# Row transposes of the second norm and of retention's q and k by DMA in place of TensorE

### What is the reference?

```python
u = _rmsnorm(h, norm1_w) * (1.0 + sc1) + sh1
q, k, v, og, cb, cc, cx, ga, gb = jnp.split(u @ w_in, split_points, axis=-1)
qh = _rotary(q.reshape(B, S, 4, 128), positions)
kh = _rotary(k.reshape(B, S, 4, 128), positions) * 128 ** -0.5
ret = _head_groupnorm(_retention(qh, kh, v.reshape(B, S, 4, 256)), ret_gn_w)
y_ret = (jax.nn.silu(og) * ret) @ w_ret_out
y_conv = (cb * _causal_conv(cc * cx, conv_w)) @ w_conv_out
h = h + g1 * ((sigmoid(ga) * y_ret + sigmoid(gb) * y_conv) @ w_o)
u2 = _rmsnorm(h, norm2_w) * (1.0 + sc2) + sh2          # the second norm
h = h + g2 * (jnp.square(jax.nn.relu(u2 @ w_ff1)) @ w_ff2)
return _rmsnorm(h, final_norm_w)
```

### What was edited?

The DMA turns q and k of every retention tile (one transpose of 128 x 1024) and every scaled row tile of the second norm (two transposes of 128 x 512, one to each half of the channels), straight into the transposed buffers. TensorE's transposes and ScalarE's copy of q and k go. ScalarE and VectorE now apply the second norm's scale and shift in place in X. The transposes are issued from SyncE's queue, in order with its loads and stores. The MLP's relu rows move to the buffer of row tiles 0 and 10, and the parts of groups 2 and 3 that were left over are scaled later in the first MLP product.

```diff
@@ SyncE
+                def qk_turn(t):
+                    p2 = t % 2
+                    w.wait_ge(s_rp, 6 * t + 6)
+                    if t >= 2:
+                        w.wait_ge(qt[p2], 16 * (t // 2))
+                        w.wait_ge(s_ro, 2 * (t - 2) + 2)
+                        w.wait_ge(s_rC, t - 1)
+                    sp.dma_start_transpose(out=qkT[p2].rearrange("p (k m) -> p k m", k=8), in_=qk_b[p2]).then_inc(qt[p2], 16)
                 w.wait_ge(s_y1y, 32)
+                qk_turn(0)
+                qk_turn(1)
                 for t in range(14):
+                    qk_turn(t + 2)
                     w.wait_ge(s_xs, 2 * t + 2)
...
+                def o_turn(t):
+                    w.wait_ge(s_y2g, 8 * (t // 4) + 8)
+                    w.wait_ge(s_osc, t + 1)
+                    for h in range(2):
+                        sp.dma_start_transpose(out=X[:, 4 * h:4 * h + 4, t * 128:(t + 1) * 128], in_=o_xs(t)[:, h, :]).then_inc(ot[t // 4], 16)
                 for t in range(16):
                     o_store(t)
+                    if t >= 2 and t % 2 == 0:
+                        o_turn(t - 2)
+                        o_turn(t - 1)
...
-                w.wait_ge(s_osc, 15)
+                o_turn(14)
+                o_turn(15)
@@ TensorE
-                def r_b(t):
...
-                    for h in range(4):
-                        pe.transpose(ptb[6][:, h * 128:(h + 1) * 128], qh_b[p2][:, h * 128:(h + 1) * 128], ident[:, :])
...
                 def r_c(t):
                     p2 = t % 2
-                    w.wait_ge(s_qk, t + 1)
+                    w.wait_ge(qt[p2], 16 * (t // 2 + 1))
...
-                def o_tpart(g, kp):
...
-                    for kk in range(2):
-                        for ti in range(4):
-                            w.wait_ge(s_osc, 4 * g + ti + 1)
-                            i = pe.transpose(ptb[b][:, kk * 512 + ti * 128:kk * 512 + (ti + 1) * 128],
-                                             blk(o_xs(4 * g + ti), 2 * kp + kk), ident[:, :])
@@ ScalarE
-                    act.copy(out=qkT[t % 2], in_=ptb[6]).then_inc(s_qk, 1)
...
                 def o_tpart(g, kp):
-                    w.wait_ge(s_oT, 4 * g + kp + 1)
+                    w.wait_ge(ot[g], 128)
                     w.wait_ge(s_vm, 32)
-                    for kk in range(2):
-                        k = 2 * kp + kk
-                        u_evict(6, kk, X[:, k, g * 512:(g + 1) * 512], k, 16, 24, s_oaT)
+                    for k in (2 * kp, 2 * kp + 1):
+                        u = X[:, k, g * 512:(g + 1) * 512]
+                        act.activation(out=u, in_=u, func=AF.Identity, scale=mT[:, 16 + k:17 + k], bias=mT[:, 24 + k:25 + k]).then_inc(s_oaT, 1)
...
-                            w.wait_ge(s_osc, 14)
-                            w.wait_ge(hs[3], 32)
-                        act.activation(out=scr[6][:, (g % 2) * 512:(g % 2 + 1) * 512], in_=pa[g % 6], func=AF.Relu).then_inc(s_rl, 1)
-                        if g % 2 == 1 and mb == 0 and n_pend < len(PEND):
+                            w.wait_ge(s_osc, 11)
+                            w.wait_ge(hs[0], 32)
+                        act.activation(out=scr[3][:, (g % 2) * 512:(g % 2 + 1) * 512], in_=pa[g % 6], func=AF.Relu).then_inc(s_rl, 1)
+                        if g >= 24 and g % 4 == 3 and mb == 0 and n_pend < len(PEND):
@@ GpSimd
-                            w.wait_ge(s_oT, 16 if g else 1)
+                            w.wait_ge(ot[3 if g else 0], 128)
```

More of the change, by code:

```diff
@@ L189, in build_program @@
         s_rq, s_rv, s_rr, s_rp = sem("r_qk_mm"), sem("r_v_mm"), sem("r_rot"), sem("r_pool")
-        s_va, s_rB, s_qk, s_rC, s_P = sem("r_v_act"), sem("r_qk_T"), sem("r_qkT"), sem("r_score"), sem("r_masked")
+        s_va, s_rC, s_P = sem("r_v_act"), sem("r_score"), sem("r_masked")
+        qt = [sem("qk_turned%d" % i) for i in range(2)]
         s_rd, s_ro, s_on = sem("r_d_mm"), sem("r_o_mm"), sem("r_o_act")
@@ L198, in build_program @@
         s_om, s_osq, s_ovr, s_ors, s_osc = sem("o_mm"), sem("o_squared"), sem("o_var"), sem("o_rstd"), sem("o_scaled")
-        s_oT, s_oaT, s_ovT = sem("o_transposed"), sem("o_u_act"), sem("o_u_dve")
+        ot = [sem("o_turned%d" % i) for i in range(4)]
+        s_oaT, s_ovT = sem("o_u_act"), sem("o_u_dve")
         ol = [sem("o_landed%d" % i) for i in range(10)]
@@ L301, in build_program @@
         qkT = [scr[2][:, 0:512].bitcast(BF16), scr[2][:, 512:1024].bitcast(BF16)]
+        qk_b = [scr[3][:, 0:512].bitcast(BF16), scr[3][:, 512:1024].bitcast(BF16)]
         qh_b = [scr[3][:, 0:256].bitcast(BF16), scr[3][:, 512:768].bitcast(BF16)]
@@ L347, in build_program @@
         f_banks = (6, 7, 4, 5, 0, 1, 2, 3)
-        PEND = [(q // 4, q % 4) for q in range(10, 16)]
+        PEND = [(q // 4, q % 4) for q in range(8, 16)]
         def hid(f, c0, c1):
@@ L355, in out_buf @@
         def out_buf(i):
-            return 3 + (i % 8) % 3
+            return 4 + (i % 8) % 3
         def out_uses(i):
@@ L487, in sp_program @@
                 for o in range(3):
-                    w.wait_ge(ys[o], 16 * sum(out_buf(i) == 3 + o for i in range(15)))
+                    w.wait_ge(ys[o], 16 * sum(out_buf(i) == 4 + o for i in range(15)))
             def pe_program(pe):
@@ L837, in pe_program @@
                         og(1)
-                    r_b(i)
                     if nx:
@@ L881, in row_mm @@
                         i.then_inc(s_rm, 1)
-                def o_tpart(g, kp):
[L884 to L890, removed]
-                    for kk in range(2):
-                        for ti in range(4):
-                            w.wait_ge(s_osc, 4 * g + ti + 1)
-                            i = pe.transpose(ptb[b][:, kk * 512 + ti * 128:kk * 512 + (ti + 1) * 128],
-                                             blk(o_xs(4 * g + ti), 2 * kp + kk), ident[:, :])
-                    i.then_inc(s_oT, 1)
                 def o_step(t):
@@ L905, in o_step @@
                         i.then_inc(s_om, 1)
-                    if t >= 6:
-                        o_tpart((t - 6) // 4, (t - 6) % 4)
                 for tb in range(4):
@@ L926, in pe_program @@
                     o_step(t)
-                n_pend = 0
                 for mb in range(2):
@@ L946, in pe_program @@
                         m.then_inc(s_f1, 1)
-                        if g % 2 == 1 and mb == 0 and n_pend < len(PEND):
-                            o_tpart(*PEND[n_pend])
-                            n_pend += 1
                     for fg in range(4):
@@ L955, in pe_program @@
                                 if mb == 0:
-                                    w.wait_ge(s_oaT, 16) if tt == 0 else w.wait_ge(s_ovT, 16)
+                                    w.wait_ge(s_m1, 32)
+                                    w.wait_ge(s_ye, 2)
                                 else:
@@ L1203, in o_step @@
                     act.activation(out=o_xs(t), in_=halves(ob[t % 10]), func=AF.Square, accum_out=ss[:, 32 + t:33 + t]).then_inc(s_osq, 1)
-                    if t >= 6 and (t - 6) % 2 == 0:
+                    if 6 <= t < 14 and t % 2 == 0:
                         o_tpart((t - 6) // 4, (t - 6) % 4)
@@ L1271, in act_program @@
                             w.wait_ge(s_fy, 2 * i + 2)
-                            act.dma_start(out=y_out[i * 128:(i + 1) * 128, :], in_=scr[o][:, :]).then_inc(ys[o - 3], 16)
+                            act.dma_start(out=y_out[i * 128:(i + 1) * 128, :], in_=scr[o][:, :]).then_inc(ys[o - 4], 16)
             def dve_program(dve):
@@ L1596, in o_tpart @@
                 def o_tpart(g, kp):
[L1597 to L1600, removed]
+                    w.wait_ge(ot[g], 128)
+                    w.wait_ge(s_vm, 32)
+                    for k in (2 * kp, 2 * kp + 1):
+                        u = X[:, k, g * 512:(g + 1) * 512]
+                        dve.tensor_scalar(out=u, in0=u, scalar1=mT[:, 16 + k:17 + k], scalar2=mT[:, 24 + k:25 + k], op0=ALU.mult,
+                                          op1=ALU.add).then_inc(s_ovT, 1)
                 def o_step(t, b):
@@ L1610, in o_step @@
                         o_scale(t - 2)
-                    if t >= 6 and (t - 6) % 2:
+                    if 6 <= t < 14 and t % 2:
                         o_tpart((t - 6) // 4, (t - 6) % 4)
@@ L1674, in dve_program @@
                         if out_uses(i):
-                            w.wait_ge(ys[o - 3], 16 * out_uses(i))
+                            w.wait_ge(ys[o - 4], 16 * out_uses(i))
                         else:
@@ L1859, in pool_program @@
                         f, tb2 = g // 2, g % 2
-                        r = scr[6][:, tb2 * 512:(tb2 + 1) * 512]
+                        r = scr[3][:, tb2 * 512:(tb2 + 1) * 512]
                         w.wait_ge(s_rl, i + 1)
```

### What does the profiler show before the change?

One profiled execution on the slowest core, in us unless ns is written; L12 is line 12 of the kernel. 1 busy time (PEld: TensorE's weight loads), 2 busy tenths in 40 slices (PEclk: granted clock), 3 DMA queues, 4 the chain that ended last, 5 costly groups with the idle time before them and its releaser, 6 DMA issues.

```text
span 1282.9 us, 18232 instructions; the slowest of 8 cores (1279.0 to 1282.9 us)
## 1 busy us (share of the span) xinstructions
PE 1208.5 (94%) x6121; PEld 577.2 (45%) x6240; DVE 514.7 (40%) x966; ACT 412.5 (32%) x715; POOL 484.3 (38%) x501
## 2 busy tenths in 40 slices
PE   2579999999999999998999999999999999999997
PEld 0244544444344455554444444544444444444444
DVE  5556567776222267776126333510001450000145
ACT  1364543222111146666422222443310123331012
POOL 1368000100100079997643222366630236662012
PEclk8779999999999999999999999999999999999999
DMA  9949900965934321116851223996455459846223
GB/s 171 215 127 213 163 13 1 132 93 72 125 43 63 44 48 26 34 26 83 141 129 36 99 99 94 191 165 92 67 76 89 108 145 177 129 66 97 42 99 124
DMA packets 100940, 126.93 MB, mean 99 GB/s; under 512 B 19440, under 2 KB 83952, under 8 KB 100848
## 3 DMA queue, kind: packets, MB, share of 16 engines
q0 software_dynamic: 67632, 70.26, 39.6%
q1 hardware_dynamic: 30912, 47.36, 12.2%
q10 hardware_dynamic: 2304, 8.13, 1.6%
HBM read 175.54 MB, written 16.78 MB: 150 GB/s over the span
## 4 chain that ended last, share of the span: by engine, by line
PE 88%; DMA 4%; DVE 3%; issue 2%; ACT 1%; POOL 1%; DVEq 0%; POOLq 0%; SPq 0%; ACTq 0%
PE PS L495 84%; DMA ring<-w_in 3%; DMA X<-x_pre 1%; PE PS L794 1%; PE PS L894 1%; PE PS L795 1%; PE PS L783 1%; PE PS L564 0%; ACT Z L1006 0%; PE PS L528 0%; PE PS L759 0%; PE PS L770 0%; PE PS L756 0%; POOL ring L1716 0%; DVE Z L1329 0%
## 5 line engine op out<-in xcount | busy, mean ns | idle before, releaser
L495 PE MATMUL PS<-X,ring 128*128 128x512 bf16 x2500 | 563.5, 380 | 8.1 <-ACT scr L1147 4.4
L495 PEld LDWEIGHTS PS<-X,ring 128*128 128x128 bf16 x2560 | 249.3, 98 | 304.3 <-issue 8.4
L495 PE MATMUL PS<-ring,Z 128*128 128x512 bf16 (+1 forms) x893 | 202.7, 379 | 5.5 <-ACT Z L1006 3.2
L495 PEld LDWEIGHTS PS<-ring,Z 128*128 128x128 bf16 x912 | 89.2, 99 | 108.9 <-issue 10.3
L1668 DVE TENSOR_TENSOR AR<-PS,G_t 128x512 f32<-128x512 f32 x16 | 11.1, 691 | 294.9 <-PE PS L495 294.9
L495 PE MATMUL PS<-Y,ring 128*128 128x512 bf16 x502 | 121.5, 385 | 5.7 <-DVE Y L1472 2.8
L1243 ACT ACTIVATE scr<-PS 128x512 f32<-128x512 f32 x128 | 76.3, 597 | 140.7 <-PE PS L495 135.4
L495 PE MATMUL PS<-ring,X 128*128 128x512 bf16 x496 | 114.7, 379 | 1.1
L495 PE MATMUL PS<-ring,Y 128*128 128x512 bf16 (+1 forms) x519 | 113.2, 373 | 0.5
L1866 POOL TENSOR_TENSOR Z<-scr 128x512 bf16<-128x512 f32 x64 | 66.9, 1048 | 38.3 <-ACT scr L1243 38.2
L1866 POOL TENSOR_TENSOR Y<-scr 128x512 bf16<-128x512 f32 x64 | 66.6, 1041 | 36.9 <-ACT scr L1243 36.7
(11 more groups left out here) (182 smaller groups left out, 1305.8 us busy)
## 6 DMA issues: line engine op xcount, KB each, us to landing
ring<-w_ff POOLq DMA_DIRECT2D x32, 1024.0 KB, 10.0
ring<-w_in POOLq DMA_DIRECT2D x17, 1024.0 KB, 22.2
ring<-w_ada POOLq DMA_DIRECT2D x12, 1024.0 KB, 13.4
scr<-x_main SPq DMA_DIRECT2D x23, 512.0 KB, 12.1
scr<-h1s SPq DMA_DIRECT2D x32, 256.0 KB, 3.9
y<-scr ACTq DMA_DIRECT2D x15, 512.0 KB, 4.4
h1s<-scr SPq DMA_DIRECT2D x12, 512.0 KB, 4.9
scr<-x_pre SPq DMA_DIRECT2D x8, 512.0 KB, 13.3
```

Source lines behind the costliest of these rows:

```text
L495: return pe.matmul(out, lhsT, rhs, start=k == 0, stop=k == last)
```

### What were the times without the change?

| what | value |
|---|---|
| time, median of 3 | 1283.19 us (1282.74 to 1283.27) |
| profiled execution | 1284.57 us, span 1282.9 us on its slowest core |
| busy, share of the span | PE 94%, DVE 40%, ACT 32%, POOL 38% |
| retention, 456 to 598 us | PE busy 139.10, DVE 108.55, ACT 95.44, POOL 124.22 us; DMA share 0.16 |
| merge, output projection, start of the MLP, 662 to 850 us | PE busy 186.51, DVE 82.19, ACT 55.22, POOL 62.95 us; DMA share 0.51 |
| granted TensorE clock, 456 to 598 and 662 to 850 us | 1.00 and 1.00 |
| one group of eight transposes (L894) | starts at 833.00 us, the next product at 833.45 us |
| DMA issues from 590 to 600 us, to landing | one load of w_ro 12.0, one of w_in 23.2, one transpose 16.8 us |

### Faster or slower?

About level: a run takes 0.43% more time than it did.

The changed kernel is slightly slower: the ratio to the kernel before is 1.0043 (95% interval 1.0024 to 1.0062), from 1288.05 and 1290.28 us against 1282.74 to 1285.05 us in six executions of the kernel before. The forecast was 1276.0 us, so about 13 us are missing. The profiled execution took 1288.05 us, with a span of 1286.3 us on its slowest core.

A forecast was written before the change was run, and what follows sets the result against it. The prediction took TensorE to bound the kernel in both places; 7.2 us (second norm) plus 0.5 us (retention) minus 0.5 us (last turn) gave 7.2 us saved, so 1276.0 us, range 1269.5 to 1286.0.

The forecast's parts named there:

- the charge for the last turn: Retention's last q and k turn, issued beside two weight loads: counted as a cost of 0.5 us.
- The 7.2 us of the second norm: Second norm: sixteen groups of transposes leave TensorE at 0.45 us each, nothing else paces that stage, all 7.2 us counted.
- retention would gain almost nothing: Retention: 7.2 us of transposes leave TensorE, but VectorE and ScalarE close a 9.15 us loop, so almost nothing is gained.
- a turn of 3.0 us costs nothing inside the passes: Retention passes: the DMA transpose lands 3.0 us after issue, before the scores start, costing nothing.
- the 0.5 us counted as gained: Retention passes: about 0.5 us gained with q and k turned by DMA.
- The case for the other side: Last retention turn 12 us late, second norm's turns delay first MLP product some 5 us: about 1293 us; chance of slower 0.13.

### Why was the prediction wrong?

It was forecast that the kernel would take 1276.0 us (1269.5 to 1286.0), 7.2 us less, and it took 1288 to 1290 us, 5.5 us (0.43%) more.

**The main cause** is a single DMA transfer. The turn (the transpose by DMA) of retention's last q and k tile is issued within 1 us of two weight loads of 1 MB, and lands after 13.9 us on the slowest core where the other fifteen land after 3.1 us. The score products of that tile come next in TensorE's program, so it waits 9.5 us (5.8 to 9.5 us over the eight cores), and then runs 1.7 us longer at half clock. With the two loads held back until that turn had landed, no turn took over 4.8 us on any core and the ratio to the kernel before went from 1.0043 to 0.9978, or 8 us. With retention's turns alone the kernel lost 11.8 us (ratio 1.0092), with the second norm's alone it gained 5.7 us (0.9956). TensorE was not out of work: at least the eight products of 512 columns right behind the scores do not read the turned tile, and wait for it by program order alone. No run here puts them first.

**The step that failed** is the charge for the last turn. The prediction saw the danger: a transpose beside the same loads had taken 16.8 us in the trace of before. It then charged only 0.5 us, since this turn is issued some 4 us earlier than that one, ahead of most of the loads' packets. The charge should have been about 11 us (9.5 us of waiting and 1.7 us of clock on the slowest core). With 11.2 us in place of 0.5 us, and the 5.7 us that the second norm gave in place of 7.2 us, the forecast's own sum comes to 1288.2 us, which is an estimate, as the wait differs from core to core. The argument compared the turn with the other transpose, and not with the loads. They were issued at 591.90 and 592.88 us in the trace of before, and their first packets moved between 594 and 595 us. In the changed kernel, with the loads issued at 592.11 and 593.09 us, the turn was issued at 592.75 us, between the two, but its first packets moved only after 597.0 us, when the loads had moved 201 of theirs. Being 4 us ahead of a transfer that was itself in the thick of them bought 3 us (13.9 against 16.8 us), and not 13.

Nor is it brought through once it has begun, as it is made of many small packets. From 600 to 604 us its queue moved 571 packets and 0.15 MB, the loads' queue 572 packets and 0.57 MB: one for one, whatever their size. In a quiet pass the same queue moved 1051 packets in 2 us. The Trainium skill, "DMA: Bandwidth & Descriptors", section "Queues, rings and completion order", says that each DMA engine takes turns between the queues that have work, one packet at a time; the equal counts of 571 and 572 agree with it. No run here changes the size of the packets, and why the first of them came so late stays open.

**The 7.2 us of the second norm**, sixteen groups of transposes of 0.45 us each that leave TensorE, were right in mechanism, and near in size. With the second norm's turns alone the traces show the stretch from retention's last scores to the first relu shorter by about 4.5 us and the relu stretch by about 3 us, where no turn is late. In execution time it is 5.7 us. On the slowest core of that kernel 2.0 us went back: its turns, under the MLP's weight loads, landed after up to 22.3 us, and GpSimd had to wait 11.2 us before it might overwrite their source. In the changed kernel no core shows that wait. The prediction had asked only when the turned rows are read, and not when their source is written again.

**That retention would gain almost nothing from the 7.2 us of transposes that leave TensorE there** was right. With seven of eight transposes of q and k simply left out in fifteen passes, the ratio was 0.9998 (0.9987 to 1.0010) and a pass still took 9.18 us. VectorE and ScalarE close a loop of that length, as the prediction had it: statistics, rotary products, mask, shift, normalization, copy, statistics.

**That a turn of 3.0 us costs nothing inside the passes** was right as well. The scores waited 0.2 to 0.4 us in most passes, 4.1 us in twelve waits, and with the loads held back retention from first to last score product took 138.4 to 138.5 us on seven cores, against 138.8 to 138.9 us before: the mask behind the scores had slack, and the 0.5 us counted as gained are about there.

**The case for the other side**, a late last turn and turns of the second norm that hold up the first MLP product, was given 1293 us and a chance of 0.13. Its first half is what happened; its second half is not, as the second norm's turns alone gained 5.7 us. For the first half, the only transpose beside weight loads in the trace of before had given the answer already: 16.8 us.

### What carries over to other kernels?

Before work goes from a compute engine to the DMA, look for the one tile whose transfer meets the large loads, and price that tile by a transfer of the same kind that met them already; fifteen good ones don't pay for it, where the reader of that tile comes next in TensorE's program. If the loads are needed much later, put them behind the small urgent transfer with a semaphore. Issuing the small transfer a little ahead of them is not enough: here it was issued before the second load and 0.6 us behind the first, and 201 packets of the loads went ahead of its first one. Taking work off TensorE is worth its time only in stages that TensorE paces, which the period of the pass against each engine's chain tells, and not TensorE's busy share.

### What was not expected of the hardware?

The same stop of TensorE sometimes costs its clock and sometimes not. Ahead of the first product with the turned output rows, TensorE waits 2.3 to 2.4 us for GpSimd (`Y<-scr,Y`) on every core of all six kernels. With the loads behind the last turn, seven of eight cores show a granted clock of 0.92 from 640 to 662 us, and on core 0 the eight products behind the stop take 3.15 us (656.60 to 659.75 us) where they take 1.73 us at full clock. Core 0 of this kernel and of the one with only the second norm's rows by DMA, where no core falls (the number behind the fifth engine is the clock):

```profile
640.00:662.00 22.00, 19.65 (x84) 8.43 (x83) 0.00 (x0) 5.37 (x9) 12.07 (x11) 0.92 0.19 49
```

```profile
640.00:662.00 22.00, 19.60 (x91) 8.80 (x91) 2.01 (x4) 6.99 (x11) 11.24 (x10) 1.00 0.35 95
```

From there to the first relu the cores at 0.92 take 1.7 us longer (213.2 against 211.5 us from the last transposes of the output rows, cores 0 of the two kernels). The two kernels lie 1.0 us apart by their medians and 2.8 us by their ratios, so the clock is of the size of the distance between them. In the kernel before one core of eight shows 0.92, in the kernel without most transposes of q and k four do, in the changed kernel one shows 0.94, and with retention's q and k alone none falls.

A shorter stop can do it too. With the loads behind the last turn, TensorE waits 2.0 us for ScalarE ahead of the last score products on all eight cores; seven go on at full clock, and core 2 takes 2.84 us for the next eight products.

The Trainium skill, "TensorE: Matmul & The Clock Gate", section "The HAM clock gate (the "warmup" mystery)", says that the clock follows how busy the engine has been of late; the half clock behind the stop of 9.5 us agrees, and stops of 2.0 to 2.4 us fall on either side. What decides between them no run here shows.
